# First tiles of a mixer's input projection: inverse roots spread inside the rows of w_ada, the norm ahead of w_ada's columns, positions loaded later, and weight products in front of the next rows of w_ada

## The chip, the cores and the metric

The kernel runs on one core of one Trainium2 chip. The metric is the device time of one execution in microseconds (us).

## What is computed

Two transformer blocks on one sequence of 256 tokens of width 1024, all in float32. The change touches only the entry of the first block:

```python
c_act = jax.nn.silu(c)
ada = c_act @ w_ada[l] + b_ada[l]                     # c is 1 x 1024, w_ada is 1024 x 6144
sh_m, sc_m, g_m, sh_f, sc_f, g_f = jnp.split(ada, N_ADA, axis=-1)
h = modulate(rmsnorm(x, norm_mix_g[l]), sh_m, sc_m)   # norm(x) * (1 + sc_m) + sh_m
proj = h @ w_in                                       # first step of the mixer
```

Behind it come latent and gated attention, a convolutional feed-forward block, and a second block with two attention layers and two feed-forward layers.

## The kernel before

Activations are kept with features on the partitions: a tile `i` of the input (8 of them, `i` = 0 to 7) is 128 features by 256 tokens. A float32 product is built from three products in a faster format: every operand is split into a high and a low part, and `three` (lines 1069 to 1071) issues high x high, high x low and low x high. For a weight the parts are `whi` (ScalarE, line 1552 for the first chunks) and `wlo` (VectorE, line 1959); for an input tile they are the two halves of `HX` (high by ScalarE, line 1626; low by VectorE, line 1922).

The order of all work is written out by hand in `stages()`, as a list of steps. Each engine walks through the whole list and issues its own share of every step in that order; semaphores tie the engines together. So an engine that waits in one step holds up all of its later steps.

The first part of the kernel goes tile by tile through the input. For tile `i` these steps stand in the list:

- `ada_rows i`: TensorE multiplies silu(c) with 1 MB of `w_ada` for this tile (8 matmuls of 32x256 at line 1171, shown as 16 in the profile) into PSUM, ScalarE copies the sums to `PB` (line 1576).
- `ada_columns i`: TensorE turns the copied rows into columns (2 matmuls, line 1183), VectorE sums them and makes shift `ADA` and scale `GS` of the tile (lines 1973, 1979, 1980).
- `quarter i 0` and `quarter i 1`: `whi` and `wlo` of two quarters (128x512) of a chunk of `w_in`.
- `mix_norm i`: VectorE multiplies the tile of `x` by the inverse roots `RB` into `QM` (line 2098). `mix_tile i`: ScalarE makes the high half of `HX` from `QM`, `GS` and `ADA` (line 1626); VectorE makes the full value in `TT` (line 2105) and then the low half (line 1922), for which the high half must be there.
- `slice`: TensorE's products of tile `i` with its chunk of `w_in`, in 8 parts of three matmuls of 128x256 each. They accumulate over the tiles in four PSUM banks. A part waits for both halves of its tile's `HX` and for both parts of its quarter of the weights.

Ahead of the tiles stand `warm` (matmuls on a tile of ones that nobody reads, line 1113, shown as 2 each), `x_squares`, `total` (sums of squares, line 1079, then the root on ScalarE and its reciprocal at line 1926), `spread` (TensorE copies the inverse roots across partitions, line 1094) and `copy_rms` (ScalarE moves them to `RB`, line 1619).

In the tile loop `next_tile(i + 1, ...)` emits `ada_rows i+1`, then two parts of tile `i`, then `ada_columns i+1`, the quarters, `mix_tile i+1` and `mix_norm i+2`; the other six parts of tile `i` follow. `positions` and `angles` are rotary-position work on VectorE that the loop also carries. For the last tiles (6 and 7) the loop has an order of its own, which the change leaves as it is.

SyncE issues all loads, in one queue: constants, `x`, then for j = 0 to 7 the 1 MB block j of `w_ada` (line 1005) and half a chunk of `w_in` (512 KB, line 1012); behind j = 0 the positions (128 KB, line 1018). The destinations of the `w_ada` blocks are, in order, `raw2`, `raw3`, `KM`, `QF`, `KF`, `V` and two halves of `GA`.

Of the kernel before, what the change touches and what calls it, by code (L numbers as in the profile page):

```python
# [129 lines left out]
def stages():  # L130

    out = []
    emit = lambda *s: out.append(s)
# [177 lines left out]


    emit("silu_c")
    emit("warm", 28, 0)
    emit("x_squares")
    emit("total", "x", 7)
    emit("ada_rows", 0)
    emit("spread", "x", 7)
    emit("copy_rms", "x", 7)
    emit("warm", 1, 0)  # L320
    emit("ada_columns", 0)
    emit("mix_norm", 0)
    emit("quarter", 0, 0)
    emit("mix_tile", 0)
    emit("quarter", 0, 1)
    emit("mix_norm", 1)
    emit("warm", 4, 0)

    def next_tile(i, slice_before, slice_between):

        slice_before()
        emit("ada_rows", i)
        slice_between()
        emit("ada_columns", i)
        emit("quarter", i, 0)
        emit("mix_tile", i)
        emit("quarter", i, 1)
        if i < 7:
            emit("mix_norm", i + 1)

    for i in range(7):
        s, parts = i // 2, [(i % 2, t) for t in range(8)]
        if i == 6:
            emit("slice", 3, LAST_PARTS)
            break
        next_tile(i + 1, lambda: None, lambda: emit("slice", s, parts[0:2]))
        if i % 2 == 0:
            st["have"] = s
            taken(s)
        if i < 4:  # L350
            if i == 0:
                emit("positions")
            emit("angles", i)
        elif i == 4:
            emit("tables", 0)
            emit("final_gain")
        if i < 5:
            emit("slice", s, parts[2:])
        else:

            emit("tables", 1)
            next_tile(7, lambda: emit("slice", s, parts[2:5]), lambda: emit("slice", s, parts[5:7]))
            st["have"] = 3
            taken(3)
            emit("signs")
            emit("root_table")
            emit("slice", s, parts[7:])
            ensure(4)
        if i % 2:
            st["done"] = s  # L370
# [468 lines left out]
def _build(nc, ctx, wall, wada, smalls, pos, xt, masks, lam4, alibi8, alibi16, gfin, out):  # L839
# [145 lines left out]
    def sync(e):  # L985
# [28 lines left out]
        for j in range(8):  # L1014
            load_ada(j)
            load_half(j // 2, j % 2)
            if j == 0:
                e.dma_start(posi, pos).then_inc(*up("d_pos", 0, 16))
        e.dma_start(TRI[:, :], masks).then_inc(*up("d_tri", 0, 16))
        e.dma_start(LV[:, :], lam4).then_inc(*up("d_lam", 0, 16))  # L1020
# [26 lines left out]
    def tensor(e):  # L1047
# [3 lines left out]
        def bank(b):  # L1051
            if b in free:
                on.wait_ge(*free[b])
# [53 lines left out]
        for step, *a in STEPS:  # L1107
# [52 lines left out]
                free[a[1]] = ("a_rb", a[0])  # L1160


            elif step == "ada_rows":

                p, = a
                on.wait_ge("a_c", 0)
                bank(4 + p % 2)
                on.wait_ge(f"d_ada{p}", 0)
                for k in range(8):
                    q = k % 4  # L1170
                    m = e.matmul(
                        PS[32 * q:32 * q + 32, 4 + p % 2, 0:256], CA[:, k:k + 1].to_broadcast([128, 32]),
                        first_ada[p][:, k * 256:k * 256 + 256], start=k < 4, stop=k >= 4)
                m.then_inc(*up("t_arow", p))
                free[4 + p % 2] = ("a_arow", p)
            elif step == "ada_columns":
                p, = a
# [20 lines left out]
            elif step == "slice":  # L1198
                s, parts = a
# [11 lines left out]
            elif step == "part":  # L1211
                n, src, b, k = a
# [311 lines left out]
    def scalar(e):  # L1524
# [9 lines left out]
        for step, *a in STEPS:  # L1534
            if step == "weights" and a[1] not in BOTH_PARTS:
# [6 lines left out]
                for half in halves:  # L1542
                    c = half_cols(n, half)
                    e.activation(whi[place(n)][:, c], raw[i % RAW][:, c], ACT.Copy).then_inc(*up("a_whi", (n, half)))  # L1544
            elif step == "quarter":
                tile, piece = a
                n, q = tile // 2, 2 * (tile % 2) + piece
                on.wait_ge(f"d_first{tile}", 0)
# [360 lines left out]
    def vector(e):  # L1909
# [22 lines left out]
        for step, *a in STEPS:  # L1932
# [16 lines left out]
                        wlo[place(n)][:, c], raw[i % RAW][:, c], f32(whi[place(n)][:, c]), ALU.subtract).then_inc(  # L1949
                        *up("v_wlo", (n, half)))  # L1950

            elif step == "quarter":
                tile, piece = a
                n, q = tile // 2, 2 * (tile % 2) + piece
                on.wait_ge("a_whi", (n, q))
# [613 lines left out]
```

## Time and profile before

| | |
|---|---|
| median of 3 runs | 1002.73 us (1002.03 to 1002.77) |
| the profiled execution: its own time | 1001.97 us |
| its span in the trace | 999.9 us |
| TensorE matmul busy | 991.0 us, 99% of the span |
| VectorE, ScalarE busy | 719.4 us (72%), 597.8 us (60%) |
| HBM read | 194.61 MB, mean 196 GB/s over the span |
| DMA in the first two of 40 slices (25 us each) | 367 and 404 GB/s |

The time of an execution is 2.1 us above the span of its trace. A matmul's end in the trace is modelled: each product of 128x256 is drawn 0.28 us long, while the next one starts 0.12 us after it. So a gap on TensorE is read from the starts of two neighbours and not from the busy share. Times in the trace count from the span's start.

### The profile page before, as it was taken

How to read it: one execution, taken by the hardware profiler on the slowest of the kernel's cores; microseconds unless marked ns; L12 is line 12 of the kernel's file. 1: busy time of each engine (PE TensorE's matmuls, PEld its weight loads, DVE VectorE, ACT ScalarE, POOL GpSimd, SP SyncE). 2: the span in 40 equal slices, each digit the busy share in tenths (PEclk: the TensorE clock that was granted, in tenths of full speed). 3: DMA queues.
4: the chain of work that ended last, by engine and by line, in shares of the span. 5: the costliest groups of instructions: out<-in, count | busy, mean ns of one | idle time of the engine just before them, and what ended most of it. 6: DMA issues, size and time to landing. Idle time of an engine off the chain costs nothing.

```text
span 999.9 us, 16659 instructions
## 1 busy us (share of the span) xinstructions
PE 991.0 (99%) x6652; PEld 891.9 (89%) x6652; DVE 719.4 (72%) x1225; ACT 597.8 (60%) x1010; POOL 0.4 (0%) x5
## 2 busy tenths in 40 slices
PE   9999999999999999999999999999999999999997
PEld 8899999998888888999999888888999899888886
DVE  5898888878888888887658665655776558565652
ACT  4778665557566657767647445554665547455452
POOL 0000000000000000000000000000000000000000
PEclk9999999999999999999999999999999999999999
DMA  9975667535556664563326655555554327555521
GB/s 367 404 251 183 261 231 288 201 137 211 209 195 234 221 238 166 211 211 127 127 85 217 210 205 198 182 177 206 214 187 144 127 106 253 194 186 176 205 82 42
DMA packets 28443, 196.72 MB, mean 197 GB/s; under 512 B 3152, under 2 KB 3664, under 8 KB 5584
## 3 DMA queue, kind: packets, MB, share of 16 engines
q1 hardware_dynamic: 28224, 195.41, 54.6%
q8 instruction: 53, 0.87, 0.4%
q10 hardware_dynamic: 144, 0.26, 0.1%
q14 instruction: 22, 0.18, 0.1%
HBM read 194.61 MB, written 1.05 MB: 196 GB/s over the span
## 4 chain that ended last, share of the span: by engine, by line
PE 95%; DMA 1%; DVE 1%; ACT 1%; issue 1%; SPq 0%; DVEq 0%; ACTq 0%
PE PS L1382 16%; PE PS L1269 10%; PE PS L1069 8%; PE PS L1252 8%; PE PS L1070 7%; PE PS L1071 7%; PE PS L1273 5%; PE PS L1255 4%; PE PS L1222 3%; PE PS L1225 3%; PE PS L1223 3%; PE PS L1361 2%; PE PS L1363 2%; PE PS L1362 2%; PE PS L1303 2%; PE PS L1304 2%
## 5 line engine op out<-in xcount | busy, mean ns | idle before, releaser
L1948 DVE TENSOR_TENSOR wlo<-raw,whi 128x1024 fp32r<-128x1024 f32 x306 | 358.4, 1217 | 61.0 <-ACT whi L1544 58.3
L1544 ACT ACTIVATE whi<-raw 128x1024 fp32r<-128x1024 f32 x300 | 297.8, 1047 | 58.7 <-PE PS L1382 53.1
L1069 PE MATMUL PS<-HX,whi 128*128 128x256 f32 x496 | 145.1, 293 | 0.9 <-ACT GA L1735 0.5
L1070 PE MATMUL PS<-HX,whi 128*128 128x256 f32 x496 | 140.2, 283 | 0.0
L1071 PE MATMUL PS<-HX,wlo 128*128 128x256 f32 x496 | 140.1, 282 | 0.0
L1269 PE MATMUL PS<-HX,whi 128*128 128x512 f32 x416 | 130.4, 395 | 0.0
L1252 PE MATMUL PS<-HX,whi 128*128 128x512 f32 x320 | 113.3, 398 | 0.0
L1069 PEld LDWEIGHTS PS<-HX,whi 128*128 128x128 f32 x496 | 94.8, 191 | 6.6 <-issue 4.3
L1070 PEld LDWEIGHTS PS<-HX,whi 128*128 128x128 f32 x496 | 95.0, 191 | 0.2
L1071 PEld LDWEIGHTS PS<-HX,wlo 128*128 128x128 f32 x496 | 94.9, 191 | 0.0
L1273 PEld LDWEIGHTS PS<-HX,wlo 128*128 128x128 f32 x416 | 78.1, 188 | 18.2
L1255 PE MATMUL PS<-HX,wlo 128*128 128x256 f32 x320 | 89.8, 281 | 0.0
L1273 PE MATMUL PS<-HX,wlo 128*128 128x256 f32 x416 | 81.7, 278 | 0.0
L1382 PE MATMUL PS<-whi,Oh 128*128 128x512 f32 x240 | 74.2, 391 | 0.0
L1382 PE MATMUL PS<-wlo,Oh 128*128 128x512 f32 x240 | 73.9, 389 | 0.0
L1382 PE MATMUL PS<-whi,Ol 128*128 128x512 f32 x240 | 73.9, 389 | 0.0
L1252 PEld LDWEIGHTS PS<-HX,whi 128*128 128x128 f32 x320 | 60.1, 188 | 14.8
L1269 PEld LDWEIGHTS PS<-HX,whi 128*128 128x128 f32 x416 | 65.1, 189 | 1.9
L1852 ACT ACTIVATE PB<-PS 128x512 f32<-128x512 f32 x26 | 15.6, 599 | 84.1 <-PE PS L1273 84.1
L2433 DVE TENSOR_TENSOR PB<-PS,PB 128x512 f32<-128x512 f32 x26 | 18.0, 691 | 64.0 <-ACT PB L1852 64.0
L1255 PEld LDWEIGHTS PS<-HX,wlo 128*128 128x128 f32 x320 | 60.4, 189 | 0.3
L1222 PE MATMUL PS<-HX,whi 128*128 128x256 f32 x192 | 54.6, 285 | 0.1
(280 smaller groups left out, 2016.8 us busy)
## 6 DMA issues: line engine op xcount, KB each, us to landing
raw<-wall SPq DMA_DIRECT2D x151, 1024.0 KB, 5.0
raw<-wada SPq DMA_DIRECT2D x18, 1024.0 KB, 5.0
raw<-wall SPq DMA_DIRECT2D x8, 512.0 KB, 16.8
GA<-wada SPq DMA_DIRECT2D x2, 1024.0 KB, 21.6
GA<-alibi SPq DMA_DIRECT2D x1, 2048.0 KB, 9.4
raw<-wall SPq DMA_DIRECT2D x2, 768.0 KB, 5.8
X<-xt SPq DMA_DIRECT2D x1, 1024.0 KB, 5.1
KM<-wada SPq DMA_DIRECT2D x1, 1024.0 KB, 14.3
```

What stands on the lines that cost most here:

```text
L1069: e.matmul(dst, wh, a, start=start, stop=False, skip_group_check=share)
L1070: e.matmul(dst, wh, b, start=False, stop=False, skip_group_check=share)
L1071: return e.matmul(dst, wl, a, start=False, stop=stop, skip_group_check=share)
L1222: e.matmul(dst, wh, hi[:, k, :], start=k == 0 and nt == 0, stop=False, skip_group_check=True)
L1223: e.matmul(dst, wl, hi[:, k, :], start=False, stop=False, skip_group_check=True)
L1252: e.matmul(PS[:, b, :], whi[place(n)][:, at:at + 128], HX[:, k, :, :].rearrange("p h t -> p (h t)"), start=k == 0, stop=k == 7, skip_group ...
L1255: m = e.matmul(PS[:, b, 0:T], wlo[place(n)][:, at:at + 128], Hh[:, k, :], start=False, stop=k == 7, skip_group_check=True)
L1269: e.matmul(PS[:, b + nt, :], whi[place(n)][:, at + nt * 128:at + nt * 128 + 128], HX[:, k, :, :].rearrange("p h t -> p (h t)"), start=k == ...
L1273: m = e.matmul(PS[:, b + nt, 0:T], wlo[place(n)][:, at + nt * 128:at + nt * 128 + 128], Hh[:, k, :], start=False, stop=k == 7, skip_group_ ...
L1382: m = e.matmul(PS[:, 4 + 2 * t + c, :], x, w[:, at:at + 512], start=first and part == 0, stop=False, skip_group_check=True)
L1544: e.activation(whi[place(n)][:, c], raw[i % RAW][:, c], ACT.Copy).then_inc(*up("a_whi", (n, half)))
L1948: e.tensor_tensor(wlo[place(n)][:, c], raw[i % RAW][:, c], f32(whi[place(n)][:, c]), ALU.subtract).then_inc(*up("v_wlo", (n, half)))
```

## The change

Five things are changed in the list of steps, and one in the order of the loads:

- Two of the 28 `warm` matmuls ahead of the sums of squares go; one more stands ahead of `ada_columns 0`, and one more (5 in place of 4) ahead of `ada_rows 1`.
- `ada_rows 0` is cut in two: 4 of its 8 matmuls (`ada_half`), then `spread` and `copy_rms`, then the other 4.
- `mix_norm 0` stands ahead of `ada_columns 0` in place of behind it.
- The first quarter of the weights keeps its `whi` on ScalarE ahead of `mix_tile 0` (`quarter_hi`), while its `wlo` on VectorE stands behind `mix_tile 0` (`quarter_lo`).
- In the tile loop `ahead` parts of tile `i` are emitted in front of `ada_rows i+1`: none for `i` = 0, three for `i` = 1, one each for `i` = 2, 3 and 4, none for `i` = 5. Two more follow behind `ada_rows i+1` as before, and the rest behind `ada_columns i+1`.
- The load of the positions is issued behind the loads of j = 1 in place of j = 0.

The work itself stays the same, but for one more `warm`.

```diff
--- before.py
+++ after.py
@@ -311,20 +311,22 @@
 
 
     emit("silu_c")
-    emit("warm", 28, 0)
+    emit("warm", 26, 0)
     emit("x_squares")
     emit("total", "x", 7)
-    emit("ada_rows", 0)
+    emit("ada_half", 0)
     emit("spread", "x", 7)
     emit("copy_rms", "x", 7)
-    emit("warm", 1, 0)
+    emit("ada_rows", 0)
+    emit("warm", 2, 0)
+    emit("mix_norm", 0)
     emit("ada_columns", 0)
-    emit("mix_norm", 0)
-    emit("quarter", 0, 0)
+    emit("quarter_hi", 0, 0)
     emit("mix_tile", 0)
+    emit("quarter_lo", 0, 0)
     emit("quarter", 0, 1)
     emit("mix_norm", 1)
-    emit("warm", 4, 0)
+    emit("warm", 5, 0)
 
     def next_tile(i, slice_before, slice_between):
 
@@ -343,7 +345,8 @@
         if i == 6:
             emit("slice", 3, LAST_PARTS)
             break
-        next_tile(i + 1, lambda: None, lambda: emit("slice", s, parts[0:2]))
+        ahead = {0: 0, 1: 3, 5: 0}.get(i, 1)
+        next_tile(i + 1, lambda: emit("slice", s, parts[0:ahead]), lambda: emit("slice", s, parts[ahead:ahead + 2]))
         if i % 2 == 0:
             st["have"] = s
             taken(s)
@@ -355,7 +358,7 @@
             emit("tables", 0)
             emit("final_gain")
         if i < 5:
-            emit("slice", s, parts[2:])
+            emit("slice", s, parts[ahead + 2:])
         else:
 
             emit("tables", 1)
@@ -1014,7 +1017,7 @@
         for j in range(8):
             load_ada(j)
             load_half(j // 2, j % 2)
-            if j == 0:
+            if j == 1:
                 e.dma_start(posi, pos).then_inc(*up("d_pos", 0, 16))
         e.dma_start(TRI[:, :], masks).then_inc(*up("d_tri", 0, 16))
         e.dma_start(LV[:, :], lam4).then_inc(*up("d_lam", 0, 16))
@@ -1160,17 +1163,20 @@
                 free[a[1]] = ("a_rb", a[0])
 
 
-            elif step == "ada_rows":
+            elif step in ("ada_half", "ada_rows"):
 
                 p, = a
                 on.wait_ge("a_c", 0)
-                bank(4 + p % 2)
+                if step == "ada_half" or p:
+                    bank(4 + p % 2)
                 on.wait_ge(f"d_ada{p}", 0)
-                for k in range(8):
+                for k in range(4) if step == "ada_half" else range(0 if p else 4, 8):
                     q = k % 4
                     m = e.matmul(
                         PS[32 * q:32 * q + 32, 4 + p % 2, 0:256], CA[:, k:k + 1].to_broadcast([128, 32]),
                         first_ada[p][:, k * 256:k * 256 + 256], start=k < 4, stop=k >= 4)
+                if step == "ada_half":
+                    continue
                 m.then_inc(*up("t_arow", p))
                 free[4 + p % 2] = ("a_arow", p)
             elif step == "ada_columns":
@@ -1542,7 +1548,7 @@
                 for half in halves:
                     c = half_cols(n, half)
                     e.activation(whi[place(n)][:, c], raw[i % RAW][:, c], ACT.Copy).then_inc(*up("a_whi", (n, half)))
-            elif step == "quarter":
+            elif step in ("quarter", "quarter_hi"):
                 tile, piece = a
                 n, q = tile // 2, 2 * (tile % 2) + piece
                 on.wait_ge(f"d_first{tile}", 0)
@@ -1949,7 +1955,7 @@
                         wlo[place(n)][:, c], raw[i % RAW][:, c], f32(whi[place(n)][:, c]), ALU.subtract).then_inc(
                         *up("v_wlo", (n, half)))
 
-            elif step == "quarter":
+            elif step in ("quarter", "quarter_lo"):
                 tile, piece = a
                 n, q = tile // 2, 2 * (tile % 2) + piece
                 on.wait_ge("a_whi", (n, q))
```

In the changed kernel the lines of TensorE's and VectorE's code lie 3 to 6 further down. The semaphores in brackets are those that an instruction waits for: `a_` from ScalarE, `v_` from VectorE, `t_` from TensorE, `d_` a load that has landed; `d_ada2` is block 2 of `w_ada`.

VectorE, from the reciprocal of the roots to the first tile's `HX` and weights, before:

```order
L1926 RECIPROCAL ST<-ST 128x2 [waits a_sqrt]
L1973 TENSOR_REDUCE LM<-PS 128x2 [waits t_ada]
L1979 TENSOR_TENSOR ADA<-LM,SM 128x1 [waits v_aq,v_gs]
L1980 SCALAR_TENSOR_TENSOR GS<-LM,SM,GS 128x1
L2098 TENSOR_TENSOR QM<-X,RB 128x256 [waits a_rb]
L1959 TENSOR_TENSOR wlo<-raw,whi 128x512 [waits a_whi]
L2105 TENSOR_SCALAR TT<-QM,GS,ADA 128x256 [waits v_nrm,v_adab,v_gs]
L1922 TENSOR_TENSOR HX<-TT,HX 128x256 [waits a_xhi,v_tile]
L1959 TENSOR_TENSOR wlo<-raw,whi 128x512 [waits a_whi]
```

and in the changed kernel:

```order
L1932 RECIPROCAL ST<-ST 128x2 [waits a_sqrt]
L2104 TENSOR_TENSOR QM<-X,RB 128x256 [waits a_rb]
L1979 TENSOR_REDUCE LM<-PS 128x2 [waits t_ada]
L1985 TENSOR_TENSOR ADA<-LM,SM 128x1 [waits v_aq,v_gs]
L1986 SCALAR_TENSOR_TENSOR GS<-LM,SM,GS 128x1
L2111 TENSOR_SCALAR TT<-QM,GS,ADA 128x256 [waits v_nrm,v_adab,v_gs]
L1928 TENSOR_TENSOR HX<-TT,HX 128x256 [waits a_xhi,v_tile]
L1965 TENSOR_TENSOR wlo<-raw,whi 128x512 [waits a_whi] x2
```

`mix_norm 0` (QM<-X,RB) moved from behind the three instructions of `ada_columns 0` to in front of them, and the first `wlo` from in front of TT and the low half of `HX` to behind them.

TensorE around `ada_rows 2` (the matmuls on `KM`), before, from the end of tile 0's products to the start of tile 1's:

```order
L1071 MATMUL PS<-HX,wlo 128x256
L1171 MATMUL PS<-KM,CA 32x256 [waits d_ada2]
L1171 MATMUL PS<-KM,CA 32x256 x7
L1069 MATMUL PS<-HX,whi 128x256 [waits a_xhi,v_xlo,v_wlo,a_whi]
L1070 MATMUL PS<-HX,whi 128x256
L1071 MATMUL PS<-HX,wlo 128x256
```

and in the changed kernel, from the last product of tile 0 on:

```order
L1074 MATMUL PS<-HX,wlo 128x256
L1072 MATMUL PS<-HX,whi 128x256 [waits a_xhi,v_xlo,v_wlo,a_whi]
L1073 MATMUL PS<-HX,whi 128x256
L1074 MATMUL PS<-HX,wlo 128x256
L1072 MATMUL PS<-HX,whi 128x256
L1073 MATMUL PS<-HX,whi 128x256
L1074 MATMUL PS<-HX,wlo 128x256
L1072 MATMUL PS<-HX,whi 128x256
L1073 MATMUL PS<-HX,whi 128x256
L1074 MATMUL PS<-HX,wlo 128x256
L1175 MATMUL PS<-KM,CA 32x256 [waits d_ada2]
L1175 MATMUL PS<-KM,CA 32x256 x7
```

Nine matmuls of tile 1, its first three parts, moved in front of the matmuls on `KM`, and with them the wait for tile 1's `HX`.

TensorE around `ada_rows 3` (the matmuls on `QF`), before:

```order
L1069 MATMUL PS<-HX,whi 128x256
L1070 MATMUL PS<-HX,whi 128x256
L1071 MATMUL PS<-HX,wlo 128x256
L1171 MATMUL PS<-QF,CA 32x256 [waits d_ada3]
L1171 MATMUL PS<-QF,CA 32x256 x7
L1069 MATMUL PS<-HX,whi 128x256 [waits a_xhi,v_xlo,v_wlo,a_whi]
```

and in the changed kernel:

```order
L1074 MATMUL PS<-HX,wlo 128x256
L1072 MATMUL PS<-HX,whi 128x256 [waits a_xhi,v_xlo,v_wlo,a_whi]
L1073 MATMUL PS<-HX,whi 128x256
L1074 MATMUL PS<-HX,wlo 128x256
L1175 MATMUL PS<-QF,CA 32x256 [waits d_ada3]
L1175 MATMUL PS<-QF,CA 32x256 x7
L1072 MATMUL PS<-HX,whi 128x256
```

The first part of tile 2, with its wait for that tile's `HX` (`a_xhi`, `v_xlo`), moved in front of the matmuls on `QF`. The same holds for tile 3 at `KF` and tile 4 at `V`.

## Rows read from the trace of the kernel before

**Rows 1.** The page: the chain that ended last, by engine.

```profile
PE 95%; DMA 1%; DVE 1%; ACT 1%; issue 1%; SPq 0%; DVEq 0%; ACTq 0%
```

**Rows 2.** Chain of waits in order of time, first 60 us: start, length, what.

```profile
4.33 14.35 DMA KM<-wada
```

**Rows 3.** Timeline, 18 to 19 us, TensorE: start, length, engine, line, operation, count [idle before].

```profile
18.05 0.28 PE L1071 MATMUL PS<-HX,wlo 128*128 128x256 f32 x1
...
18.72 1.07 PE L1171 MATMUL PS<-KM,CA 128*32 128x256 f32 x16 [0.39 <-DMA KM<-wada]
```

**Rows 4.** Timeline, 20 to 23 us, from the columns of tile 2 to its HX.

```profile
20.53 0.38 PE L1183 MATMUL PS<-SM,PB 128*128 128x128 f32 x2
...
21.23 0.21 DVE L1980 SCALAR_TENSOR_TENSOR GS<-LM,SM,GS 128x1 f32<-128x1 f32 x1
...
21.48 0.60 ACT L1626 ACTIVATE HX<-QM,ADA,GS 128x256 fp32r<-128x256 f32 x1 [0.72 <-DVE GS L1980]
...
22.41 0.43 DVE L1922 TENSOR_TENSOR HX<-TT,HX 128x256 fp32r<-128x256 f32 x1
...
22.79 0.28 PE L1071 MATMUL PS<-HX,wlo 128*128 128x256 f32 x1
...
23.00 1.07 PE L1171 MATMUL PS<-QF,CA 128*32 128x256 f32 x16
```

**Rows 5.** Timeline, 24 to 28 us, the same for tile 3.

```profile
24.82 0.38 PE L1183 MATMUL PS<-SM,PB 128*128 128x128 f32 x2
...
26.69 0.43 DVE L1922 TENSOR_TENSOR HX<-TT,HX 128x256 fp32r<-128x256 f32 x1
...
27.29 1.07 PE L1171 MATMUL PS<-KF,CA 128*32 128x256 f32 x16
```

**Rows 6.** Timeline, 7 to 16 us: the head, up to the first product.

```profile
7.48 1.29 DVE L2068 TENSOR_TENSOR SQ<-SQ,QM 128x512 f32<-128x512 f32 x2
...
8.71 1.90 PE L1079 MATMUL PS<-ONES,SQ 128*128 128x64 f32 x16
...
10.54 1.07 PE L1171 MATMUL PS<-raw,CA 128*32 128x256 f32 x16
...
11.54 0.43 PE L1094 MATMUL PS<-SM,ST 128*128 128x128 f32 x2
...
11.67 0.38 ACT L1576 ACTIVATE PB<-PS 128x256 f32<-128x256 f32 x1 [0.77 <-PE PS L1171]
...
12.11 0.44 PE L1183 MATMUL PS<-SM,PB 128*128 128x128 f32 x2
...
12.93 0.21 DVE L1980 SCALAR_TENSOR_TENSOR GS<-LM,SM,GS 128x1 f32<-128x1 f32 x1
...
13.55 1.07 PE L1171 MATMUL PS<-raw,CA 128*32 128x256 f32 x16
...
13.58 0.60 ACT L1626 ACTIVATE HX<-QM,ADA,GS 128x256 fp32r<-128x256 f32 x1 [0.68 <-DVE QM L2098]
...
14.44 0.42 DVE L1922 TENSOR_TENSOR HX<-TT,HX 128x256 fp32r<-128x256 f32 x1
...
15.01 0.36 PE L1069 MATMUL PS<-HX,whi 128*128 128x256 f32 x1 [0.40 <-DVE HX L1922]
```

**Rows 7.** Loads issued at 3.33 and 3.83 us, to landing; instruction queue, 14 to 16 us.

```profile
raw<-wada SPq DMA_DIRECT2D x1, 1024.0 KB, 10.2
...
raw<-wall SPq DMA_DIRECT2D x1, 512.0 KB, 10.9
...
q8 instruction: 1, 0.02, 3.1%
```

**Rows 8.** Windows: us, busy (x count) by engine, PEclk, DMA share, GB/s.

```profile
2.00:4.00 2.00, 2.00 (x11) 2.00 (x11) 0.17 (x1) 0.60 (x3) 0.00 (x0) 1.00 0.95 312
...
4.00:6.00 2.00, 2.00 (x20) 2.00 (x19) 0.00 (x0) 1.12 (x2) 0.00 (x0) 1.00 1.00 418
...
15.00:18.70 3.70, 3.32 (x26) 3.13 (x26) 3.22 (x10) 1.71 (x4) 0.00 (x0) 1.00 1.00 416
```

## The prediction

> **What bounds the kernel now.** I read the page first: of the chain that ended last, 95% is TensorE's own work and 1% each VectorE's, ScalarE's, loads and issue [rows 1]. So a change counts only by what it does to TensorE's gaps. Then I followed the chain in order of time. After the head it starts from one load: block 2 of w_ada, into KM, issued at 4.33 and landed at 18.68 us [rows 2]. From there TensorE runs without a gap for many tens of us. The timeline around that point shows how large its gap is: the last product of tile 0 starts at 18.05, the matmuls on KM at 18.72 [rows 3]. Where nothing is late the same step takes 0.21 us (22.79 to 23.00) [rows 4], so the load costs 0.46 us. Ahead of it lies a second gap: TensorE idled 0.40 us before the first product at 15.01, which waited for the low half of HX from VectorE [rows 6]. These two gaps, 0.86 us together, are all that this change can win in the stretch it touches.
>
> **The head (warm matmuls, half rows, spread, norm, first quarter).** I followed the changed order with the durations of the rows. Two warm matmuls less are 4 of the profile's; in the window 4 to 6 us 20 of these took 2 us [rows 8], so TensorE would be 0.4 us earlier at the sums, at 8.3 in place of 8.71. The first squares are ready about there: the first of two equal operations that began at 7.48 and lasted 1.29 together [rows 6] ends near 8.15. The sums (1.90) then end at 10.2, the roots' reciprocal at 10.7, and half of the w_ada rows (0.5 of the 1.0 us between 10.54 and 11.54) at 10.65. Spread starts near 10.85 in place of 11.54. The other half of the rows starts 0.26 later and ends at 11.6, the copy of the rows to PB starts at 11.7 as before, and the columns start at 12.15 against 12.11 [rows 6]. So spread is 0.7 us earlier and mix_norm 0 leaves the way, but GS of tile 0 is ready when it was (12.93 + 0.21 = 13.14), since it hangs on the rows and not on the roots. What is won: ScalarE's high half waited for QM until 13.58; now it waits for GS and starts near 13.2, 0.36 earlier, ending at 13.8. VectorE's low half follows at 13.85 in place of 14.44. But wlo of the first quarter now stands behind it: it starts 0.35 to 0.42 after the low half and takes 0.68, ending near 14.9, against 14.86 for the low half before. The first product needs both. It starts at 15.05 against 15.01. **The head is worth +0.04 us**: what the norm wins, the delayed wlo gives back.
>
> The fifth warm matmul (0.2 us) stands in front of w_ada's block 1: TensorE gets there near 13.5, as before (13.55), and is done at 14.6, so it is hidden by the wait for VectorE until 15.05. The positions' 128 KB moved behind that block save it 0.3 us of a queue that moves 418 GB/s [rows 8]: it landed at 3.33 + 10.2 = 13.5 [rows 7] and will at 13.2. That is hidden by the same wait. The blocks behind keep their bytes in front, so KM lands at 18.7 as before. VectorE reads the positions at 19 us, long after they land. SyncE issues the same loads; those that wait for the w_ada rows 0 and 1 are issued at most 0.4 us later, into a queue that is full.
>
> **Three parts of tile 1 in front of the matmuls on KM.** Nine products at 0.12 us are 1.08 us. They need tile 1's HX, which is ready when TensorE gets there (below: 2.46 after that tile's columns, against 2.47 of TensorE's own work). TensorE is then ready for KM at 19.35, past the landing. **The gap of 0.46 us goes: -0.46.**
>
> **One part in front of the matmuls on QF, KF and V.** This is the term that decides. From the columns of tile 2 (20.53) VectorE makes GS (21.23), ScalarE the high half (21.48), VectorE the low half (22.41 + 0.43 = 22.84) [rows 4]. From such an end to a product that waits for it 0.15 us pass (14.44 + 0.42 = 14.86 to 15.01) [rows 6]. So tile 2's first product can start 2.46 us after its columns. TensorE's own work between, the columns and six parts of tile 1, is 2.47 us (20.53 to 23.00); tile 3 shows the same, 2.45 against 2.47 [rows 5]. Before, the matmuls on QF (1.0 us) stood between as well, and hid the chain with a microsecond to spare. Now the part stands in front of them, and fewer parts are left behind the columns: three for tile 1, since three went ahead and two between, and five for tiles 2 and 3. TensorE has 2.47 - 1.08 = 1.39 us of work for tile 2's chain of 2.46, and 2.47 - 0.36 = 2.11 us for tile 3's and tile 4's. It waits **1.07 + 0.35 + 0.35 = +1.77 us**. What is queued behind each wait is the w_ada matmuls, whose data has long landed, and with them the next tile's columns, so the next chain starts later too: the waits add up. For tile 5 nothing is put ahead, and its chain is covered again.
>
> **Sum:** +0.04 - 0.46 + 1.77 = +1.35 us. The unknown is the chain's length under the new order. From below: if the low half could follow the high half at once (its end 22.08 in place of 22.41), the waits shrink by 0.3 each and the sum is +0.4. From above: a product after a wait is drawn 0.36 and not 0.28 [rows 6], so three new starts add up to 0.24, and the head may miss by 0.3: +1.9. I take +1.35, since two tiles showed the chain to 0.01 us.
>
> **A rule against this.** The window 15 to 18.7, which holds gaps of 0.4 us at either end, has a granted clock of 1.00, the upper of the two levels, 2.4 GHz [rows 8]; nothing in these rows says that short gaps cost clock. The Trainium skill, page "TensorE: Matmul & The Clock Gate", section "The HAM clock gate", says the clock falls from 2.4 to 1.2 GHz after idle time of TensorE. By that rule the new wait of 1.07 us, longer than any gap in these rows, could cost clock as well, and the sum would be that of rival 4, +2.9; by the rows it stays +1.35.
>
> **Rivals.**
> 1. *HX comes in time and only the gaps go.* For it: two gaps are there to win. Against it: rows 4 and 5. It would need the chain to be a microsecond shorter than shown. -0.46, and with the head's gap too -0.86: 1002.3 to 1001.9.
> 2. *Given back later.* A later wait for VectorE, ScalarE or a load, which does not move with TensorE, would swallow the loss: about 1002.7. For it: 3% of the chain is not TensorE's [rows 1]. Against it: those engines are fed by TensorE and shift with it.
> 3. *A refill of TensorE's instructions falls into w_ada's block 1*, clearly slower. One 16 KB packet of the instruction queue ran on one of the DMA engines between 14 and 16 us [rows 7], inside KM's transfer. From the half chunk landed at 3.83 + 10.9 = 14.7 to KM at 18.7 there are 3.95 us for 1 MB, while 0.5 MB before took 1.2: it was late by 1.5 us. If the refill comes earlier, block 1 lands at 14.7, its matmuls end at 15.8, and the first product at 15.85 is 0.8 later: +2.1, 1004.9. It decides only from a landing past 14.0. Against it: TensorE reaches that place at the same time and with as many instructions as before.
> 4. *The clock falls* in the 1.07 us wait. Between 2 and 4 us 11 matmuls took as long as 20 did between 4 and 6 [rows 8], a slow stretch though the clock column says 1.00 for both; 3 us of that cost 1.5 more: +2.9, 1005.6.
>
> That the order is not really changed is excluded by the order itself.
>
> **Numbers.** The profiled execution took 1001.97 us, 0.8 below the median of the runs shown; by the sum it becomes 1003.3, and the median 1002.73 becomes 1004.1, which I predict. Chances: forecast 0.66 (its own range 1003.1 to 1004.7), rival 1 0.12, rival 2 0.10, rival 3 0.08, rival 4 0.04. The range 1002.0 to 1005.1 takes in the forecast, rival 2, most of rival 1 and of rival 3. About 0.2% (2 us) is what a measurement of this kernel tells from no change. No case gives 2 us less: 0.02 for noise. Slower by over 2 us: rivals 3 and 4 and a tail of the forecast, 0.15. The rest, 0.83, is no change.
>
> **What would show it.** Right: no wait at the matmuls on KM, which start near 19.35; a wait of about 1.1 us at tile 2's first product near 23.6, released by the low half of HX, and two of 0.35 near 28.3 and 33.0; first product near 15.05. Wrong: the matmuls on QF starting before 23.0, the first product before 14.8 or past 15.3, or a granted clock under 1 after 20 us.

## The result, and the profile after

| | before | changed |
|---|---|---|
| median of 8 runs | 1002.34 us (1001.89 to 1002.77) | 1004.99 us (1004.46 to 1005.94) |
| span of the profiled execution | 999.9 us | 1002.2 us |
| TensorE matmul busy | 991.0 us | 992.2 us |

The changed kernel is slower: 1.0028 times the time before, 95% interval 1.0018 to 1.0037, or 2.65 us by the medians. Ratios with an interval are estimated from the single executions and not from the medians, here and below, and can differ a little from the ratio of two medians (here 1.0026). One of the 11 executions of the run e7 below took 3577.26 us, far above all others, and is left out of its median and its ratio.

The predicted 1004.1 lay 0.9 us below and inside the stated range, on the right side of no change. As a change the forecast was +1.35 us against +2.65: 0.4 of the difference was hidden, since it started from a median of three (1002.73) that lies above the median of eight. The prediction gave 0.83 to a change of less than 2 us, and that did not hold.

The page's chain that ended last, answering to [rows 1]:

```profile
PE 95%; DVE 2%; ACT 2%; issue 1%; POOLq 0%; DVEq 0%; ACTq 0%
```

The load has left it, and VectorE and ScalarE have gone from 1% to 2% each. Who TensorE waited for, from 16 to 45 us (engine, line, waited for, us in total, times, longest):

```profile
PE PS L1072 <- DVE HX L1928: 1.6, 3, 1.0
```

Three waits for the low half of HX, 1.6 us. The kernel before has no wait for HX in this stretch. The timeline around tile 2, answering to [rows 3, 4]:

```profile
18.49 0.36 PE L1072 MATMUL PS<-HX,whi 128*128 128x256 f32 x1
...
19.73 1.07 PE L1175 MATMUL PS<-KM,CA 128*32 128x256 f32 x16
...
21.54 0.39 PE L1189 MATMUL PS<-SM,PB 128*128 128x128 f32 x2
...
22.24 0.21 DVE L1986 SCALAR_TENSOR_TENSOR GS<-LM,SM,GS 128x1 f32<-128x1 f32 x1
...
22.49 0.60 ACT L1632 ACTIVATE HX<-QM,ADA,GS 128x256 fp32r<-128x256 f32 x1 [0.72 <-DVE GS L1986]
...
23.41 0.43 DVE L1928 TENSOR_TENSOR HX<-TT,HX 128x256 fp32r<-128x256 f32 x1
...
23.99 0.36 PE L1072 MATMUL PS<-HX,whi 128*128 128x256 f32 x1 [1.00 <-DVE HX L1928]
...
24.51 1.07 PE L1175 MATMUL PS<-QF,CA 128*32 128x256 f32 x16
```

Tile 1's first part starts at 18.49, three parts ahead of the matmuls on KM, which start at 19.73 and wait for nothing. From the columns of tile 2 (21.54) to that tile's first product (23.99) there are 2.45 us, and the product ends a wait of 1.00 us. Only then do the matmuls on QF start, at 24.51 against 23.00. The same wait returns twice:

```profile
28.77 0.36 PE L1072 MATMUL PS<-HX,whi 128*128 128x256 f32 x1 [0.28 <-DVE HX L1928]
...
33.54 0.36 PE L1072 MATMUL PS<-HX,whi 128*128 128x256 f32 x1 [0.28 <-DVE HX L1928]
```

The head, answering to [rows 6]:

```profile
8.29 1.95 PE L1082 MATMUL PS<-ONES,SQ 128*128 128x64 f32 x16
...
10.16 0.64 PE L1175 MATMUL PS<-raw,CA 128*32 128x256 f32 x8
...
10.57 0.17 DVE L1932 RECIPROCAL ST<-ST 128x2 f32<-128x2 f32 x1 [1.78 <-ACT ST L1612]
...
10.88 0.40 PE L1097 MATMUL PS<-SM,ST 128*128 128x128 f32 x2
...
11.21 0.64 PE L1175 MATMUL PS<-raw,CA 128*32 128x256 f32 x8
...
11.92 0.38 ACT L1582 ACTIVATE PB<-PS 128x256 f32<-128x256 f32 x1 [0.22 <-PE PS L1175]
...
12.36 0.44 PE L1189 MATMUL PS<-SM,PB 128*128 128x128 f32 x2
...
13.18 0.21 DVE L1986 SCALAR_TENSOR_TENSOR GS<-LM,SM,GS 128x1 f32<-128x1 f32 x1
...
13.43 0.60 ACT L1632 ACTIVATE HX<-QM,ADA,GS 128x256 fp32r<-128x256 f32 x1 [0.61 <-DVE GS L1986]
...
14.13 0.42 DVE L1928 TENSOR_TENSOR HX<-TT,HX 128x256 fp32r<-128x256 f32 x1 [0.29 <-ACT HX L1632]
...
14.47 1.28 DVE L1965 TENSOR_TENSOR wlo<-raw,whi 128x512 fp32r<-128x512 f32 x2
...
15.26 0.36 PE L1072 MATMUL PS<-HX,whi 128*128 128x256 f32 x1 [0.35 <-DVE wlo L1965]
```

The sums start 0.42 us earlier, but the columns of tile 0 come 0.25 later, and the first product, now held by wlo, 0.25 later. Between the two halves of the w_ada matmuls (10.16 and 11.21) TensorE waits for the reciprocal of the roots, which ends at 10.74, and then does spread.

**A ruler.** To compare executions I use the starts of `ada_columns` of tiles 0 to 7 (before, the matmuls at line 1183), read from each timeline. Everything behind the columns of tile 7 takes the same time in all kernels of this study: span less that start is 958.9 to 959.1 us. So an execution's span is the start of the columns of tile 0, plus the way to those of tile 7, plus 959.0. In us:

| kernel | columns 0 | 0 to 1 | 1 to 2 | 2 to 3 | 3 to 4 | 4 to 5 | 5 to 6 | 6 to 7 | 0 to 7 |
|---|---|---|---|---|---|---|---|---|---|
| before | 12.11 | 3.69 | 4.73 | 4.29 | 4.29 | 4.28 | 4.27 | 3.20 | 28.75 |
| before, second profile (e10) | 12.96 | 3.69 | 4.27 | 4.28 | 4.27 | 4.27 | 4.28 | 3.19 | 28.25 |
| changed | 12.36 | 3.69 | 5.49 | 4.78 | 4.78 | 4.78 | 4.12 | 3.26 | 30.90 |
| e1, head only | 12.96 | 3.68 | 4.27 | 4.30 | 4.28 | 4.27 | 4.27 | 3.20 | 28.27 |
| e2, parts in front only | 12.89 | 3.69 | 5.50 | 4.78 | 4.78 | 4.79 | 4.12 | 3.25 | 30.91 |
| e3, positions only | 13.14 | 3.69 | 4.28 | 4.26 | 4.29 | 4.27 | 4.27 | 3.20 | 28.26 |
| e4, three parts once | 13.07 | 3.70 | 5.49 | 3.24 | 4.27 | 4.27 | 4.27 | 3.20 | 28.44 |
| e5, two parts in front | 13.10 | 3.69 | 5.49 | 5.14 | 5.13 | 5.14 | 4.13 | 3.25 | 31.97 |
| e6, early quarter | 13.84 | 3.70 | 5.49 | 4.56 | 4.56 | 4.57 | 4.13 | 3.25 | 30.26 |
| e7, one part once | 12.29 | 3.69 | 4.77 | 3.90 | 4.28 | 4.27 | 4.27 | 3.19 | 28.37 |
| e8, quarter back | 13.54 | 3.36 | 4.27 | 4.27 | 4.28 | 4.27 | 4.27 | 3.20 | 27.92 |
| e9, rows whole | 13.06 | 3.72 | 4.28 | 4.27 | 4.28 | 4.27 | 4.27 | 3.20 | 28.29 |
| e11, 22 warm, one part | 11.72 | 3.69 | 4.86 | 3.91 | 4.28 | 4.27 | 4.27 | 3.20 | 28.48 |
| e12, 22 warm | 11.72 | 3.68 | 4.90 | 4.28 | 4.27 | 4.27 | 4.28 | 3.19 | 28.87 |

### The profile page after: what moved, and what is told of

Same layout as the page of the kernel before. It is cut to its first block, busy times and chain, and to the rows that moved or that the text cites. A ratio compares the mean times of both kernels' runs of the same rounds, so it can differ in the third digit from the quotient of the medians.

```text
span 1002.2 us, 16659 instructions
## 1 busy us (share of the span) xinstructions
PE 992.2 (99%) x6652; PEld 892.0 (89%) x6652; DVE 719.4 (72%) x1225; ACT 597.6 (60%) x1010; POOL 0.4 (0%) x5
## 4 chain that ended last, share of the span: by engine, by line
PE 95%; DVE 2%; ACT 2%; issue 1%; POOLq 0%; DVEq 0%; ACTq 0%
PE PS L1388 16%; PE PS L1275 10%; PE PS L1072 8%; PE PS L1258 7%; PE PS L1073 7%; PE PS L1074 7%; PE PS L1279 5%; PE PS L1261 4%; PE PS L1228 3%; PE PS L1231 3%; PE PS L1229 3%; PE PS L1367 2%; PE PS L1369 2%; PE PS L1368 2%; PE PS L1309 2%; PE PS L1310 2%
## 5 line engine op out<-in xcount | busy, mean ns | idle before, releaser
L1279 PEld LDWEIGHTS PS<-HX,wlo 128*128 128x128 f32 x416 | 78.1, 188 | 18.2
```

What stands on the lines that cost most here:

```text
L1279: m = e.matmul(PS[:, b + nt, 0:T], wlo[place(n)][:, at + nt * 128:at + nt * 128 + 128], Hh[:, k, :], start=False, stop=k == 7, skip_group_ ...
```

## The experiments

Theory: the parts in front of the w_ada matmuls make TensorE wait for the next tile's HX, and this is nearly the whole loss. Rivals: the new head, the moved load, or a chain that does not run through VectorE. Each kernel's time is compared with that of the kernel before on the same chip. In the cuts of code, `...` stands for lines left out.

### Taking the change apart (e1, e2, e3)

**e1**, the whole change without parts in front:

```diff
-        ahead = {0: 0, 1: 3, 5: 0}.get(i, 1)
+        ahead = 0
```

> The whole change but without any product parts in front of the w_ada matmuls. Theory (the parts in front make TensorE wait for the low half of HX, and that is nearly all of the loss): the three waits for HX at tiles 2 to 4 are gone, the first product stays 0.25 us late as in the changed kernel, the matmuls on KM start near 18.5 us against 18.72 before, and the time is 0.2 us under the kernel before. Rival (the new head or the moved load of the positions is what costs): it stays 1 us or more above the kernel before.

Measured: 1002.34 us against 1002.39, ratio 1.0001 (0.9992 to 1.0009). The waits for HX at tiles 2 to 4 are gone and with them the loss. The time is level with before and not 0.2 us under it, which this interval can't tell apart. The matmuls on KM started at 19.10, not at 18.5, because the columns of tile 0 started at 12.96 in this execution.

**e2**, the kernel before with only the table of parts in front:

```diff
-        next_tile(i + 1, lambda: None, lambda: emit("slice", s, parts[0:2]))
+        ahead = {0: 0, 1: 3, 5: 0}.get(i, 1)
+        next_tile(i + 1, lambda: emit("slice", s, parts[0:ahead]), lambda: emit("slice", s, parts[ahead:ahead + 2]))
...
-            emit("slice", s, parts[2:])
+            emit("slice", s, parts[ahead + 2:])
```

> The kernel before with nothing but the parts in front (3 for tile 1, 1 each for tiles 2 to 4). Theory: waits for the low half of HX of 1.0, 0.3 and 0.3 us; columns of tile 2 at +0.76 us, of tile 5 at +2.25 us against before, and 2.1 us more in all. Rival (the loss lies in the head): 0.5 us less than the kernel before, the gap at KM won.

Measured: 1005.12 us against 1002.39, ratio 1.0027 (1.0017 to 1.0038). TensorE's waits up to 45 us:

```profile
PE PS L1070 <- DVE HX L1923: 2.1, 4, 1.0
```

Four waits of 2.1 us in all: one in the head, 0.57, which the kernel before has as well, and three behind it of 1.00, 0.28 and 0.28. Step by step the way from column to column is that of the changed kernel within 0.01 us. The whole was expected 2.1 us above before: the way from columns 0 to 7 is 2.16 longer than in the first profile of before (30.91 to 28.75), while the medians differ by 2.7. The 0.5 between them is the matter of e10 below. The parts in front are the loss, whichever head stands ahead of them.

**e3**, only the load of the positions moved:

```diff
-            if j == 0:
+            if j == 1:
                 e.dma_start(posi, pos).then_inc(*up("d_pos", 0, 16))
```

> The kernel before with only the load of the positions moved behind the loads of j = 1. From the changed kernel, where KM landed at 18.35 against 18.68 us: TensorE's gap in front of the matmuls on KM shrinks by 0.3 us and the time falls by 0.3 us. What the prediction said (blocks behind keep their bytes in front): KM lands as before, 0.0 us.

Measured: 1002.55 us against 1002.39, ratio 1.0002 (0.9993 to 1.0011). No gain. There was no gap at KM in this execution to shrink (19.29, columns of tile 0 at 13.14), so the 0.3 us expected could not appear. Nor is the earlier landing that it rested on an effect of this edit: here KM landed near 18.5 us (4.21 + 14.3), and in e10, with the positions in their old place, near 18.2.

### The gap at KM is not always there (e10)

e1 and e3 both started late and without the gap. So the kernel before was profiled once more, with no edit.

> The kernel before once more, unchanged, for a second profile. Theory (in most executions the warm matmuls take 8.3 to 9 us and not 7.9, since TensorE's pace rises later, so that TensorE reaches the matmuls on KM behind their landing): the columns of tile 0 near 13.0 us and 28.3 us from there to the columns of tile 7, with no gap at KM. Rival (the gap at KM is there always): 28.75 us.

Measured: columns of tile 0 at 12.96, 28.25 us to those of tile 7. The window 4 to 6 us of the second profile, answering to [rows 8]:

```profile
4.00:6.00 2.00, 2.00 (x13) 2.00 (x13) 0.00 (x0) 1.11 (x2) 0.00 (x0) 1.00 1.01 406
```

And from its timeline the sums and the matmuls on KM:

```profile
9.56 1.90 PE L1079 MATMUL PS<-ONES,SQ 128*128 128x64 f32 x16
...
19.11 1.07 PE L1171 MATMUL PS<-KM,CA 128*32 128x256 f32 x16
```

Between 4 and 6 us TensorE issued 13 warm matmuls where the first profile had 20. Its pace rose later, so the 28 warm ones ended later and the sums started at 9.56 in place of 8.71. TensorE then reached KM at 19.11, past the landing (4.22 + 14.0, near 18.2), without a gap. Of the six profiles in this study with 28 warm matmuls, four began the sums at 9.49 to 9.74 us and two at 8.71 and 8.89; the one shown ahead of the prediction was the earliest. The time of this second profiled execution, 1002.34 us, is the median of before in the table above; that of the first, 1001.97, lies near its low end (1001.89). So an execution without the gap is at least as typical as one with it. The granted clock reads 1.00 in this window as well, so the later rise is read from the counts. The Trainium skill, page "TensorE: Matmul & The Clock Gate", section "The HAM clock gate", says that the number of matmuls which run before the clock rises differs between runs of one kernel; these counts agree (20 and 13 in the same window).

### Where parts in front cost, and where not (e4, e5, e6)

**e4**, three parts of tile 1 in front, none of the others, on the kernel before:

```diff
-        next_tile(i + 1, lambda: None, lambda: emit("slice", s, parts[0:2]))
+        ahead = {1: 3}.get(i, 0)
+        next_tile(i + 1, lambda: emit("slice", s, parts[0:ahead]), lambda: emit("slice", s, parts[ahead:ahead + 2]))
...
-            emit("slice", s, parts[2:])
+            emit("slice", s, parts[ahead + 2:])
```

> The kernel before with three parts of tile 1 in front of the matmuls on KM, and none for the other tiles. Theory (parts in front cost only where the chain to the next HX is not covered by the w_ada matmuls): the matmuls on QF start near 22.7 us (23.00 before), no wait for HX at the front of a w_ada step, tile 2's first product behind QF at 23.75 (24.0 before) held by HX, and 0.3 us less in all. Rival (what costs is that the matmuls on KM start 0.8 us late, and with them the next chain): 0.7 us more.

Measured: 1002.66 us against 1002.39, ratio 1.0001 (0.9992 to 1.001). The way from columns 1 to 2 grows to 5.49 as in the changed kernel, and that from 2 to 3 falls to 3.24, because the matmuls on QF now cover the chain to tile 2's HX. 28.44 us in all are 0.3 under the first profile of before, as expected, but 0.2 over the second, which has no gap: there the three parts win nothing, and the new order costs 0.2. No product waits for HX in front of a w_ada step. One thing was not expected: block 1 of w_ada landed at 14.7 us, as late as rival 3 of the prediction had it:

```profile
14.71 1.07 PE L1172 MATMUL PS<-raw,CA 128*32 128x256 f32 x16 [0.30 <-DMA raw<-wada]
```

The instruction queue's packet ran between 14 and 16 us here too, so the refill that rival 3 blames is not the cause. It cost nothing: this execution began late, and from the columns of tile 0 to those of tile 1 there are 3.70 us as elsewhere.

**e5**, the suspected cost doubled:

```diff
-        ahead = {0: 0, 1: 3, 5: 0}.get(i, 1)
+        ahead = {0: 0, 1: 3, 5: 0}.get(i, 2)
```

> The changed kernel with two parts in front for tiles 2, 3 and 4 in place of one (the cost doubled). Theory: the cycle from columns to columns is chain (2.45) + parts in front + w_ada matmuls and two parts (1.81); it grows from 4.78 to 5.14 us for three tiles, and the time by 1.1 us over the changed kernel. Rival (the wait is for the first product only and the order costs nothing further): within 0.2 us of the changed kernel, since the same products are only done earlier.

Measured: 1005.97 us against 1002.23, ratio 1.0037 (1.0024 to 1.005). The three cycles are 5.14, 5.13 and 5.14 us, and from columns 0 to 7 it takes 1.07 us more than the changed kernel, as expected. This is the clearest of the tests: a part in front is not work done earlier. It stands between the end of one chain and the start of the next, and each 0.36 us of it is added to every cycle.

**e6**, the chain shortened on VectorE: the first quarter of the weights of tiles 2 to 5 in front of the w_ada matmuls.

```diff
         slice_before()
+        if 2 <= i <= 5:
+            emit("quarter", i, 0)
         emit("ada_rows", i)
         slice_between()
         emit("ada_columns", i)
-        emit("quarter", i, 0)
+        if not 2 <= i <= 5:
+            emit("quarter", i, 0)
```

> The changed kernel with the first quarter of the weights of tiles 2 to 5 (whi and wlo) in front of the w_ada matmuls, so that VectorE no longer makes wlo between GS and the low half of HX. Theory (VectorE's own queue is part of the chain): columns to first product falls from 2.45 to 2.15 us, the cycle from 4.78 to 4.47, and the time is 0.9 us under the changed kernel. Rival (the chain is bound by GS and ScalarE's high half alone): 2.45 stays, no difference.

Measured: 1004.65 us against 1002.23, ratio 1.0021 (1.0012 to 1.003). The cycle falls from 4.78 to 4.56, not 4.47, and the way from columns 0 to 7 from 30.90 to 30.26, 0.64 us in place of 0.9. In the medians, +2.42 us over before against +2.65 for the changed kernel, this gain is not clear of the noise. Tile 2 in its timeline:

```profile
23.03 0.38 PE L1192 MATMUL PS<-SM,PB 128*128 128x128 f32 x2
...
23.98 0.60 ACT L1635 ACTIVATE HX<-QM,ADA,GS 128x256 fp32r<-128x256 f32 x1 [1.24 <-DVE GS L1989]
...
24.68 0.43 DVE L1931 TENSOR_TENSOR HX<-TT,HX 128x256 fp32r<-128x256 f32 x1 [0.29 <-ACT HX L1635]
...
25.25 0.36 PE L1075 MATMUL PS<-HX,whi 128*128 128x256 f32 x1 [0.77 <-DVE HX L1931]
```

From the columns to the first product 2.22 us against 2.45, and no wlo between: VectorE's wlo was 0.23 us of the chain. Now the low half waits 0.29 us for ScalarE's high half, and that end bounds it. So the direction of the theory holds, at about three quarters of the size.

### The head (e8, e9)

**e9**, the head without parts in front, the eight matmuls of w_ada's row 0 whole and ahead of spread:

```diff
     emit("ada_half", 0)
+    emit("ada_rows", 0)
     emit("spread", "x", 7)
     emit("copy_rms", "x", 7)
-    emit("ada_rows", 0)
...
-        ahead = {0: 0, 1: 3, 5: 0}.get(i, 1)
+        ahead = 0
```

> The new head without parts in front, and with the eight matmuls of w_ada's row 0 whole and ahead of spread. If splitting them makes the columns late, the columns of tile 0 come at 12.1 again (12.36 in the changed kernel) and the first product near 15.0 (15.26). If the delayed wlo is the only cause, the first product stays at 15.26.

Measured, in one execution: the columns of tile 0 start at 13.06 and the first product at 16.00. Neither of the absolute times expected (12.1 and 15.0) can be compared, since this execution began its sums late, at 9.52:

```profile
9.52 1.90 PE L1082 MATMUL PS<-ONES,SQ 128*128 128x64 f32 x16
...
12.48 0.38 ACT L1582 ACTIVATE PB<-PS 128x256 f32<-128x256 f32 x1 [0.77 <-PE PS L1175]
...
13.06 0.38 PE L1189 MATMUL PS<-SM,PB 128*128 128x128 f32 x2
```

Counted from the start of the sums the columns come 3.54 us later; in e1, with split rows, 4.02 (8.94 to 12.96), in the changed kernel 4.07, in the kernel before 3.40. **With the rest of the new head in place, splitting costs 0.5 us.** The timelines show where it goes. From the start of the first w_ada matmul to the copy of the rows to PB there are 1.13 us in e9 and before (10.54 to 11.67), and 1.76 in the changed kernel (10.16 to 11.92): between the halves TensorE waits about 0.2 us for the reciprocal and then does spread, 0.33 from its start to that of the second half, which stood behind the whole row before. The second warm matmul costs nothing in the changed kernel, where the columns start 0.06 us behind the end of the copy, as before. In e9, where the copy is early, they start 0.20 behind it; that this is the warm matmul was not tested by itself.

**e8**, the head without parts in front, wlo of the first quarter back in its old place:

```diff
-    emit("quarter_hi", 0, 0)
+    emit("quarter", 0, 0)
     emit("mix_tile", 0)
-    emit("quarter_lo", 0, 0)
...
-        ahead = {0: 0, 1: 3, 5: 0}.get(i, 1)
+        ahead = 0
```

> The new head without parts in front, and with wlo of the first quarter back in front of the low half of HX. Theory (the delayed wlo gives back what the early norm wins): from the columns of tile 0 to the first product 2.6 us in place of 2.90, and from the columns of tile 0 to those of tile 1 3.4 in place of 3.69. Rival (the w_ada matmuls of row 1 and the warm ones in front of them hold the first product): 2.90 stays.

Measured, in one execution: 2.57 us from the columns of tile 0 to the first product and 3.36 to the columns of tile 1:

```profile
13.54 0.44 PE L1188 MATMUL PS<-SM,PB 128*128 128x128 f32 x2
...
14.50 0.68 DVE L1964 TENSOR_TENSOR wlo<-raw,whi 128x512 fp32r<-128x512 f32 x1
...
15.54 0.43 DVE L1927 TENSOR_TENSOR HX<-TT,HX 128x256 fp32r<-128x256 f32 x1
...
16.11 0.36 PE L1071 MATMUL PS<-HX,whi 128*128 128x256 f32 x1
```

With the norm ahead and wlo made while ScalarE makes the high half, the low half of HX comes last again, and the first product starts 2.57 us behind the columns in place of 2.90. The early norm is worth 0.33 us, and the delayed wlo spends all of it.

### Is there a version that beats both (e7, e11, e12)

**e7**, the kernel before with the positions moved and one part in front for tile 1 alone:

```diff
-        next_tile(i + 1, lambda: None, lambda: emit("slice", s, parts[0:2]))
+        ahead = {1: 1}.get(i, 0)
+        next_tile(i + 1, lambda: emit("slice", s, parts[0:ahead]), lambda: emit("slice", s, parts[ahead:ahead + 2]))
...
-            emit("slice", s, parts[2:])
+            emit("slice", s, parts[ahead + 2:])
...
-            if j == 0:
+            if j == 1:
                 e.dma_start(posi, pos).then_inc(*up("d_pos", 0, 16))
```

> The kernel before with the positions moved and one part of tile 1 in front of the matmuls on KM, nothing else. Theory: KM has landed at 18.35 when TensorE is ready at 18.67, no wait for HX anywhere behind, one part done that stood behind: 0.4 us under the kernel before. Rival (the next loads, on QF, then hold TensorE): 0.1 us or less.

Measured: 1002.52 us against 1002.23, ratio 1.0001 (0.9992 to 1.001). Its profiled execution began early (columns of tile 0 at 12.29), had no gap at KM and needed 28.37 us, 0.4 less than the first profile of before. Over all executions nothing is left of it. That this is because most of them have no gap to fill fits e1, e3 and e10, but is not shown execution by execution.

**e12**, the kernel before with fewer warm matmuls:

```diff
-    emit("warm", 28, 0)
+    emit("warm", 22, 0)
```

> The kernel before with 22 warm matmuls in place of 28 at the start. Theory (in most executions the sums of squares wait for the warm matmuls and not for the squares): the sums start near 8.3 us whatever the pace, the gap at KM is there, 0.5 us under the kernel before. Rival (a gap in front of the sums keeps TensorE's clock low): the pace rises later still, and the time is the same or above.

**e11**, the same together with e7's edits.

> 22 warm matmuls, the positions moved, and one part of tile 1 in front of the matmuls on KM. Theory: the sums start near 8.3 us, TensorE reaches KM with one part done and after the landing, 28.35 us from the columns of tile 0 to those of tile 7: 0.9 us under the kernel before. Rival as for 22 warm matmuls alone: the same time or above.

Measured: e12 1001.85 us against 1002.20, ratio 0.9998 (0.9989 to 1.0007); e11 1001.42 us against 1002.20, ratio 0.9992 (0.9983 to 1.0001). TensorE's waits up to 45 us, first in e12:

```profile
PE PS L1171 <- DMA KM<-wada: 0.5, 1, 0.5
```

and in e11:

```profile
PE PS L1070 <- DVE HX L1923: 0.5, 1, 0.5
...
PE PS L1080 <- DVE SQ L2069: 0.2, 1, 0.2
```

The sums start at 8.21 and 8.22 us, held in e11 by the squares; the gap at KM is back in e12 and filled in e11. So the sums and the gap are where they were expected. By the medians e12 is 0.35 us under before (0.5 expected) and e11, the lowest of the study, 0.8 (0.9 expected). But both intervals reach 1, so a gain over the kernel before is not shown.

## Why the prediction was wrong, point by point

- **The mechanism of the loss was right.** The three waits are at the places named, released by the low half of HX: 1.00, 0.28 and 0.28 us, where 1.07, 0.35 and 0.35 were forecast. Columns to first product was put at 2.46 us and is 2.45. Rival 1 is out, as HX did not come in time. So is rival 2: behind the columns of tile 7 the kernel takes 959.0 us as before, so nothing is given back. Rivals 3 and 4 did not occur: block 1 of w_ada held nothing in the changed kernel, and the granted clock stayed at 1.00 through the longest wait:

```profile
22.00:24.00 2.00, 1.00 (x10) 0.83 (x8) 1.93 (x7) 1.12 (x2) 0.00 (x0) 1.00 1.00 414
```

  The pace agrees: behind the wait the second and third product start 0.12 us apart (24.18 and 24.30), as ahead of it. What the Trainium skill, page "TensorE: Matmul & The Clock Gate", section "The HAM clock gate", says of a clock that falls after idle time did not show at 1.0 us.
- **The step that failed is the sum, in four of its terms and by 0.2 us in the head.** Between the columns of tile 0 and those of tile 7 it had -0.46 + 1.77 = +1.31 us. Measured against a profile of before that has no gap (30.90 to 28.25) it is +2.65. That the medians differ by the same 2.65 is partly chance, as they hold the head too and single executions of the changed kernel differ by up to 1.5 us. Against the first profile, whose gap the change did fill, it is +2.15, so the sum was short even for the execution that it was made for.
- *-0.46 for the gap at KM.* The gap was in the profile shown, but e10, e1 and e3 show executions without it. The term is worth 0 in these three. This is 0.46 of the 1.34 missing, and it comes from reading one execution's gap as the kernel's.
- *The three parts of tile 1.* They were counted 1.08 us from columns 1 to 2 and cost 1.22 (5.49 to 4.27): 0.14 more. The first product of the tile starts 0.19 us behind the one in front of it (18.30 to 18.49) and its second 0.19 behind that (18.68), 0.07 each above the pace of 0.12.
- *One part in front for tiles 2 to 4.* The cycle was put 0.35 us longer and is 0.50 (4.78 to 4.28). A part that stands alone is not 0.36 us but 0.52, from its start at 23.99 to the matmuls on QF at 24.51: it starts with 0.19 to its second product and ends with 0.21 to the w_ada matmuls, where 0.12 is the pace inside a row of products. Three times 0.15 is 0.45. "Three new starts add up to 0.24" was the right idea at half the size, as it had the slow start and not the switch to the w_ada matmuls, and it was left out of the sum.
- *"For tile 5 ... its chain is covered again."* The part done ahead should have been given back there, 0.36 us. From columns 5 to 6 only 0.15 came back:

```profile
37.97 1.28 ACT L1573 ACT_TABLE_LOAD   x1
...
39.26 0.42 ACT L1573 ACTIVATE COS<-PT 128x256 f32<-128x256 f32 x1
...
39.58 0.36 ACT L1582 ACTIVATE PB<-PS 128x256 f32<-128x256 f32 x1
...
40.00 0.44 PE L1189 MATMUL PS<-SM,PB 128*128 128x128 f32 x2
```

  ScalarE loads the table for the cosine (1.28 us) ahead of its copy to PB, which the columns of tile 6 need. In e10 the copy ends at 37.82 and the columns start at 38.02; where they wait for it, as here, 0.06 us pass (39.94 to 40.00). So ScalarE's chain was only 0.14 shorter than TensorE's own work, and that is nearly all that could come back. e5 shows the same wait in a row, 0.41 us at the columns of tile 6 for PB. This is 0.21, and 0.06 more came at the next step, for which no cause is shown.
- *The head, +0.04.* It was +0.25 in the two first profiles. The start of the sums was right (8.3, measured 8.29), and the wait for the reciprocal and spread between the halves were in the sum, but from there to the columns 3.85 us were counted (8.3 to 12.15) and 4.07 are measured. The second half starts at 11.21 in place of 11.11, and the copy to PB 0.71 us behind it in place of 0.6. That early norm and late wlo cancel was right: 2.90 us from the columns to the first product in both, and e8 shows the 0.33 that they would be worth apart. In the medians the head is not seen, since e1 is level with before.
- *The positions, 0.0.* KM landed 0.3 us earlier in the changed profile, which was not forecast. It landed as early in e10, where the positions were not moved, so the move is not its cause, and e3 is level with before.
- **The chances.** The prediction put 0.83 on a change under 2 us, and its bound from above was +1.9. That bound took the gap of one execution as given; without its -0.46 it would have stood at 2.4, still under the measured 2.65 but above 2. That 1004.99 lies in the range (up to 1005.1) owes 0.4 us to the high median that the forecast started from.

## What to carry to other kernels

Work moved in front of a producer step fills a gap only if its own inputs are there; if they come from a chain that this producer step used to cover, the work joins the loop and lengthens every cycle by its own time. Before moving it, compare the chain's length (columns to HX, 2.45 us here) with what is left behind it, and look for a second engine whose chain is nearly as long (ScalarE's, with its table load). And take the gap to be filled from more than one execution: a gap near the start of a kernel can depend, as here, on when TensorE's pace rose in that execution.

## What the runs showed of the hardware

- When TensorE's pace rises differs between executions of the same kernel: the window 4 to 6 us holds 20 matmuls in one and 13 in another of the same code, and the columns of tile 0 move from 12.11 to 12.96 us. The gap at KM takes up 0.5 of that, so that the spans are 999.9 and 1000.2 us.
- Products of 128x256 start 0.12 us apart within a tile, but 0.19 us pass to the first of a new tile and 0.19 from it to the second (18.30, 18.49, 18.68), and 0.21 to w_ada matmuls behind them (24.30 to 24.51). So a lone part of three takes 0.52 us and not 0.36.
- A load of the same block lands at times that differ by half a us with the same order of loads: KM near 18.7 us in the first profile of before and near 18.2 in the second.
